# Matrix products of constants in TensorE's waits, in a two-block fp32 network on one core

## The edit

Two helpers multiply constants into PSUM columns that nobody reads. `keep_busy(bank, count)` issues `count` products of the identity with 384 columns in bf16; `keep_busy_small(count)` issues products of 128 columns. The first is called in seven places: after the mean of n1 (20), in the first attention pair (8), after nA (26), after n3 (16), ahead of and behind nC (10 and 26), and behind the value products of the first attention group (16). The second is called at the end of each step of the inversion, `KEEP[s]` times, 17 times per group and 68 times in all. The wait for `const_act` also moves ahead of the first of them.

```diff
+KEEP = [0] * 3 + [1] * 2 + [2] * 5 + [1] * 5
...
+            def keep_busy(bank_, count):
+
+                for k in range(count):
+                    pe.matmul(PS[:, bank_, 0:3 * P], mats_b[:, 0, :], mats_b[:, 0:3, :], start=True, stop=True)
+
             pe.wait_ge(sem("consts_in"), 32)
             norm_mean(pe, "n1", N1, False)
+            pe.wait_ge(sem("const_act"), 5)
+            keep_busy(7, 20)
             pe.wait_ge(lo_ready, P_U + 2)
...
                 if first:
+                    keep_busy(7, 8)
                     pe.wait_ge(sem("proj_ev"), 4 + 1)
...
             norm_mean(pe, "nA", N1, False)
+            keep_busy(7, 26)
...
             norm_mean(pe, "n3", N2, True)
+            keep_busy(3, 16)
...
+                def keep_busy_small(count):
+
+                    for k in range(count):
+                        pe.matmul(PS[:, 7, HALF:HALF + P], mats_b[:, 0, :], mats_b[:, 0, :], start=False, stop=True,
+                                  skip_group_check=True)
+
...
                     if s - 2 in TURNED:
                         turn_u(s - 2)
+                    keep_busy_small(KEEP[s])
...
+            keep_busy(7, 10)
             norm_mean(pe, "nC", NK, True)
+            keep_busy(7, 26)
             pe.wait_ge(lo_ready, P_KV + 3)
...
                 last.then_inc(used, 1)
                 if first:
+                    keep_busy(5, 16)
                     pe.wait_ge(sem("lat_dve"), 13)
```

## The program it belongs to

```python
# first block
h = rmsnorm(x, g_pre_mix);  proj = h @ w_in
y_pool = multiscale_pool(proj[..., :512], w_pool_mix, pool_scale) @ w_br_pool
y_sb = stick_breaking_attention(q, k, v) @ w_br_sb
mix = (gates[..., :D] * y_pool + gates[..., D:] * y_sb) @ w_out
x = x + rmsnorm(mix, g_post_mix)                              # norm "nA"
h2 = rmsnorm(x, g_pre_mlp)                                    # norm "n2"
ff = square(relu(h2 @ w_up)) @ w_down
x = x + rmsnorm(ff, g_post_mlp)                               # norm "nB"
# second block, 16 meta tokens ahead of the 512 (528 in all)
hn = rmsnorm(h, pre_norm[0])                                  # norm "n3"
q, k, v, z, beta, g = f(hn @ gdn_w_in, conv, l2norm)
sol = triangular_solve(m + eye, rhs, lower=True)              # the "inversion", 16 heads
y = gated_delta_rule(...) @ gdn_w_out
h = h + rmsnorm(y, post_norm[0])                              # norm "nC"
k_nope, k_rope, v = shared_kv(h);  q = f(rmsnorm(h) @ mla_w_in)
y = (softmax_attention(q, k, v) * silu(z)) @ mla_w_out
h = h + rmsnorm(y, post_norm[1])                              # norm "nD"
```

## The kernel as it stood

| what | value |
|---|---|
| median of 3 runs | 1974.78 us (1973.57 to 1977.96) |
| the profiled execution | 1972.45 us |
| its span, first to last instruction | 1970.7 us |
| mean granted clock of TensorE | 0.986 |
| instructions | 30203 |

### Profiler output for the unedited kernel

One profiled execution on the slowest core, in us unless ns is written; L12 is line 12 of the kernel. 1 busy time (PEld: TensorE's weight loads), 2 busy tenths in 40 slices (PEclk: granted clock), 3 DMA queues, 4 the chain that ended last, 5 costly groups with the idle time before them and its releaser, 6 DMA issues.

```text
span 1970.7 us, 30203 instructions
## 1 busy us (share of the span) xinstructions
PE 1857.0 (94%) x11505; PEld 1540.8 (78%) x11641; DVE 949.9 (48%) x1661; ACT 817.8 (41%) x1478; POOL 680.2 (35%) x426
## 2 busy tenths in 40 slices
PE   6999999899999997998999999999988999999996
PEld 4677788678787876897989999998977667777774
DVE  6522213421211125665765774774755555555565
ACT  4555543341323233633633642552534433333332
POOL 3222244353534342370371272263233221222222
PEclk9999999999999998999999999999999999999998
DMA  5111123122323230420320131131132111211211
GB/s 183 54 54 54 57 94 107 53 97 86 108 79 112 75 107 22 136 76 1 89 78 22 64 90 44 54 95 49 44 109 75 54 36 62 64 53 44 73 43 54
DMA packets 72945, 140.43 MB, mean 71 GB/s; under 512 B 30560, under 2 KB 40288, under 8 KB 72576
## 3 DMA queue, kind: packets, MB, share of 16 engines
q1 hardware_dynamic: 72256, 133.98, 21.6%
q10 hardware_dynamic: 576, 4.87, 0.7%
HBM read 129.20 MB, written 9.63 MB: 70 GB/s over the span
## 4 chain that ended last, share of the span: by engine, by line
PE 47%; DVE 5%; POOL 3%; issue 2%; ACT 2%; DMA 1%; SPq 0%; ACTq 0%; POOLq 0%; DVEq 0%
PE ps L327 10%; PE ps L329 9%; PE ps L328 9%; PE ps L2756 4%; PE ps L2712 2%; PE ps L2719 2%; POOL wsp L322 1%; PE ps L2746 1%; PE ps L2432 1%; PE ps L2536 1%; PE ps L2569 1%; POOL ov L702 1%; PE ps L2574 1%; DVE aux_f L1540 1%; PE ps L2415 1%
## 5 line engine op out<-in xcount | busy, mean ns | idle before, releaser
L322 POOL TENSOR_TENSOR wsp<-raw,wsp 128x1024 fp32r<-128x1024 f32 x231 | 556.0, 2412 | 1179.0 <-ACT wsp L317 1178.8
L327 PE MATMUL ps<-h_split,wsp 128*128 128x264 f32 (+1 forms) x1488 | 525.5, 353 | 17.8 <-DVE h_split L499 5.1
L328 PE MATMUL ps<-h_split,wsp 128*128 128x264 f32 (+1 forms) x1488 | 504.4, 339 | 0.0
L329 PE MATMUL ps<-h_split,wsp 128*128 128x264 f32 (+1 forms) x1488 | 504.4, 339 | 0.0
L327 PEld LDWEIGHTS ps<-h_split,wsp 128*128 128x128 f32 x1488 | 281.7, 189 | 64.0 <-issue 24.7
L328 PEld LDWEIGHTS ps<-h_split,wsp 128*128 128x128 f32 x1488 | 282.3, 190 | 32.6 <-issue 1.9
L329 PEld LDWEIGHTS ps<-h_split,wsp 128*128 128x128 f32 x1488 | 281.5, 189 | 32.0
L317 ACT ACTIVATE wsp<-raw 128x1024 fp32r<-128x1024 f32 x231 | 240.9, 1050 | 105.9 <-PE ps L329 102.6
L327 PE MATMUL ps<-y_split,wsp 128*128 128x512 f32 (+1 forms) x496 | 195.2, 393 | 12.5 <-DVE y_split L499 6.4
L328 PE MATMUL ps<-y_split,wsp 128*128 128x512 f32 (+1 forms) x496 | 191.4, 386 | 0.0
L329 PE MATMUL ps<-y_split,wsp 128*128 128x512 f32 (+1 forms) x496 | 191.1, 385 | 0.0
(11 more groups left out here) (374 smaller groups left out, 2900.7 us busy)
## 6 DMA issues: line engine op xcount, KB each, us to landing
raw<-in_w SPq DMA_DIRECT2D x231, 512.0 KB, 3.6
m_home<-ov SPq DMA_DIRECT2D x16, 256.0 KB, 3.7
x_home<-x_res ACTq DMA_DIRECT2D x1, 2112.0 KB, 6.9
x_res<-in_x SPq DMA_DIRECT2D x4, 512.0 KB, 5.4
out<-x_res SPq DMA_DIRECT2D x8, 256.0 KB, 2.0
x_res<-x_home ACTq DMA_DIRECT2D x1, 1584.0 KB, 8.9
mats<-in_mats SPq DMA_DIRECT2D x1, 640.0 KB, 7.5
x_res<-x_home ACTq DMA_DIRECT2D x1, 528.0 KB, 4.3
```

Of the source, the lines that this page charges most:

```text
L322: pool.tensor_tensor(wsp[:, s, 1, :], raw[:, s, :], wsp[:, s, 0, :].bitcast(F32), ALU.subtract).then_inc(lo_ready, 1)
L327: pe.matmul(o, wh, xh, start=start, stop=False)
L328: pe.matmul(o, wh, xl, start=False, stop=False)
L329: return pe.matmul(o, wl, xh, start=False, stop=stop)
```

## A guess before measuring

PE's own queue was taken as the path, 94% busy. Won 6.0 us, paid 9.2, net 3.2 on the profiled 1972.45 gives 1975.65; with the runs' median 2.33 above that execution, 1978.0 us, range 1970.5 to 1982.5.

## Timing with the edit

Run time stayed within half a per cent, up by 0.27%.

The changed kernel took 1981.76 us in the median of 20 executions (1974.66 to 1986.79), the kernel before 1975.66 us in 20 of its own beside it (1973.05 to 1984.55). The ratio is 1.0027, with a 95% interval of 1.0018 to 1.0035 (it is taken over all executions and is not the quotient of the two medians): **slower by 0.27%, 5 to 6 us**. The forecast was 1978.0 us, 3.2 us up, in a range of 1970.5 to 1982.5.

A forecast was written before the change was run, and what follows sets the result against it.

The forecast's parts named there:

- After n1: Wait behind n1's mean: twenty products warm PE, ACT L802's chain starts earlier; 1.2 us won, bounds 0 and 1.6.
- In the first attention pair: Eight products, 1.4 us, in a wait behind which the clock is granted anyway; nothing won or paid.
- After nA: 26 products in 5.09 us of idle time; slices come from DVE, ACT, POOL; 0.5 us won, bounds 0 and 2.4.
- After n3: 16 products in 3.78 us of idle time; PE runs warm and following work comes forward; 2.5 us won.
- Around nC: Ten products ahead of the mean, 26 behind, in idle time; PE sets the pace; 1.8 us won.
- Behind the values: Sixteen products behind the cold value products, where PE has no idle time; 2.7 us paid on the path.
- In the inversion: PE works without pause, so 68 products are paid: 0.11 us alone, 0.17 us a pair; 6.5 us.
- The sum from the stream alone: Lower bound in the inversion: each of 68 products costs only its 0.06 us stream, 4.1 us.
- the constants also keep sparse work warm: Faster rival: inversion products also prevent low clock at 904.5 and 1372, about 1.7 us each; 1972.2 us, chance 0.18.
- Full turn of weights: Slower rival: each added inversion product costs its full weight change, 8.9 us instead of 6.5; 1980.4 us, chance 0.25.
- No hold on the clock: Rival: products of constants do not hold the clock, gains fall away, the price stays; 1984.0 us, chance 0.07.
- Sixteen hidden: Rival: the sixteen products behind the values cost nothing on the path; 1975.3 us, chance 0.08.

The follow-up runs named there:

- the waits alone: Changed kernel without the sixteen products behind the values and the 68 in the inversion: 1969.89 us, 0.9967 of the kernel before; measured again 1969.68 us, 0.9974.
- waits and values: Changed kernel without the 68 small products in the inversion: 1972.20 us, 0.9988 of the kernel before.
- waits and inversion: Changed kernel without the sixteen products behind the values: 1975.70 us, 0.9994 of the kernel before.

## Review

### Why the prediction was right, and where it was not

The direction and the size came out inside the range: +3.2 us forecast, +5.1 us measured. By its own steps:

- *After n1, 1.2 us.* Not won; this step failed. The twenty products fit in the wait (were all of them cold, they would end 1.4 us late, not 1.3). The step took it that the chain from L802 to PE's wait at 40.42 comes forward as a whole. In the five profiles whose clock held, its start did, by 1.2 us and more, but DVE's L1359 then lasted until POOL was done, and 0.3 us were left. In the other three, the changed kernel among them, the clock fell again at 21 us, at the very products that should have been sped up (0.43 us apart from 21.49), and nothing was won.
- *In the first attention pair, nothing.* The eight products cost nothing. That the clock is granted anyway behind that wait is true of the profile that the forecast was read from, but three of the six without them had 0.50 at 69 us, for 1.5 us, and none of the eight with them; four of these eight had it at 75 or 86 us instead. What is left of that in the time no run here can tell.
- *After nA, 0.5 us.* 0.2 us. The step that said DVE sets the pace was right; the rows show PE waiting for L500 at three slices. The bound of 0 was the better choice.
- *After n3, 2.5 us.* 2.4 us at the place, in eight of eight. What failed is "so it comes forward too": 1.2 us went to a low stretch at 802 in seven of the eight, and what a high clock at 829 gave went into a longer wait for the transfer of `w_home`.
- *Around nC, 1.8 us.* 2.9 us in the table against the first profile of before; the six unfilled profiles differ from it by 0 to -1.3, so 2.9 less their mean of 1.0 is 1.9 us. Right.
- *Behind the values, 2.7 us, in the wrong place.* 2.6 us in every trace with sixteen, 5.2 with 32. Right, and the fill ahead of them is worth 2.5 us at its place.
- *In the inversion, 6.5 us.* The term that was mis-sized most. 3.6 us by the ratio of the 68 alone, 4.0 by the first inversion's 1.0 us times four. The reason given (PE is the chain, so what is added is paid) held; the price of a single product came from a row with other neighbours. The sum from the stream alone, 4.1 us, was the nearest.
- *The rivals.* That the constants also keep sparse work warm is out: 68 and 136 of them left the mean clock where it was. Full turn of weights: out, by price. No hold on the clock: out, by n3, nC and the fill ahead of the values. Sixteen hidden: out.

So that the total came out near was luck in part: the price of the inversion was 2.5 us too high, and 1.8 to 4.3 us that the forecast did not have came on top. The wins were 6.0 in the forecast, and 5.8 us in the waits alone, though only some 3 us of these are found at fixed places (1.2 at n3, 1.9 at nC, 0.2 at nA), the rest in columns that vary by themselves. The payments were 9.2 in the forecast and are 6.6 (2.6 and 4.0). The whole, then, should cost 0.8 us (6.6 less 5.8) to 3.3 us (6.6 less those 3.3) and costs 5.1. The difference goes with the granted clock: over all executions its mean is 0.982 before, 0.989 with the six waits, 0.989 with waits and values, 0.988 with waits and inversion, but 0.985 and 0.986 in the two measurements of the whole. Within one kernel, an execution whose clock is 0.001 lower takes 1.3 us more in the mean, so 0.003 is 4 us. **Why the clock is lower when all parts are together stays open.** The profiles of the whole have low stretches at 1011 and 1175 or at 1047 and 1211, and both have ten microseconds of it near 1600; the kernel before had such places in its second profile as well. That an edit, by shifting all later work in time, also changes where the clock falls is seen at 802 (seven of eight, none of six); that this is the cause of the rest is argued, not shown.

### What to carry to other kernels

Products of constants in a wait can hold the clock and cost nothing there (behind nA, n3 and nC in eight of eight profiles, behind n1 in five of eight), but they are worth only what the work behind the wait was losing as the *last* to finish: read who releases the next slices, and where the time that comes forward next meets a transfer, a busy neighbour or another sparse place. Put them ahead of the first product that runs cold, inside the wait; sixteen products one loop too late cost 2.6 us, and a fill of forty shorter ones ahead of it won 2.5 us at its place. Between the steps of a serial chain on PE, each costs its own 0.06 us and buys nothing. And where the clock's low stretches vary from execution to execution by several microseconds, compare mean clocks over many executions and match traces place by place; one pair of profiles (here +11 us) tells neither the size nor the cause.

### What was unexpected of the hardware

The clock falls not only behind long waits. It went to 0.50 in attention work near 1600 us for 7 to 10 us, in the unchanged kernel too, where PE had no idle time above 0.95 us in the 12 us ahead, and beside the inversions (at 1049 and 1213 with none above 0.3 us ahead), at other places in each profile; the same kernel (waits and values) ran from 1966.08 to 1983.19 us with a mean clock from 0.994 to 0.983. And taking away a low stretch at one place can bring one 30 us later: the low level at 829 was there in six of six profiles without the products at n3 and in none of eight with them, where it stood at 802 in seven. And two engines may hold each other up where no semaphore joins them: DVE's instruction on two columns (L1359) took 2.24 instead of 0.16 us in five profiles, and in each it ended within 0.02 us of POOL's `split_low`.
